# Loading the weights of a hybrid decoder layer in transfers of 1 MB instead of 512 KB

## The chip, the cores and the metric

The kernel runs on one core of a Trainium2 chip. The metric is the device time of one execution, in microseconds (us). The times shown are those of three executions and the median of them; the profile is of one further execution.

## The reference, cut to what matters

One layer of a decoder is computed for 512 prompt tokens and 64 sample tokens (576 in all), in float32. A combined projection feeds two recurrent groups (GLA and SSD), their outputs go through one output projection, and a feed-forward part with a short convolution follows.

```python
xn = _rmsnorm(x, p['n_mix_pre'])
proj = xn @ p['w_in']                      # 2048 -> q, k, v, g, lr, z, xbc, dt
o, S = _gla_chunked(q, k, v, lg, s_gla)    # 4 heads
y, h = _ssd_chunked(xs, dt, dt * A, Bm, Cm, h0)   # 16 heads
mix = concat([o_gla, y]) @ p['w_out']      # 2048 -> 2048
x = x + _rmsnorm(mix, p['n_mix_post'])
u = _rmsnorm(x, p['n_ffn_pre']) @ p['ffn_w_in']   # 2048 -> 11264
a, b = split(causal_dwconv(u))
x = x + _rmsnorm((silu(a) * b) @ p['ffn_w_out'], p['n_ffn_post'])   # 5632 -> 2048
```

## The kernel before, in words

All weights are laid out in DRAM as 386 units of 128 x 8 x 128 float32, 512 KB each, in the order in which TensorE uses them. Each unit passes through four engines:

- SyncE (SP) loads it into one of the two halves of the tile `raw` (`weights_in`, L350): unit 2i+j goes to `raw[:, j]`, once `lo_ready` says that GpSimd has finished with the unit that was there before. Its landing raises `raw_in[j]`.
- ScalarE (ACT) rounds it into one of four slots of `w_hi` (`weight_hi`, L431), once it has landed and TensorE is done with the unit four before it (`units_done`).
- GpSimd (POOL) subtracts the rounded part into the same slot of `w_lo` (`weight_lo`, L377) and raises `lo_ready`. This also frees the half of `raw`.
- TensorE (PE) multiplies: for each 128 x 128 piece three products (`w_hi` by `x_hi`, `w_hi` by `x_lo`, `w_lo` by `x_hi`; L923 and L926), 48 matmuls for a unit. It waits for `lo_ready` ahead of each unit.

The order on every engine is written out by hand, and every engine works through its own list in order. On ACT the calls of `weight_hi` stand between all its other work: activations, squares, roots, and the issue of the loads and stores on its own DMA queue. So an instruction of ACT, or a load that ACT issues, that stands behind a `weight_hi` can't start before the weights of that call have landed.

The stages, with the units that PE uses in them: the start, in which the input is split into `x_hi` and `x_lo` (units 0 to 3); the convolution channels (2 to 25); 32 tiles of the projection, with the two recurrences computed beside them in gaps (26 to 89); the output projection in two passes (90 to 105, with the end of the GLA group in `late`, and 106 to 121); and 22 blocks of the feed-forward part, each of 8 units up and 4 down (122 to 385). In the first feed-forward block PE can't yet run behind other work, as nothing is left to be done beside it.

Before the feed-forward part and at the start SP's list holds other loads: the input at the start (L343 to L348), and the kept outputs of the SSD group (L363 to L368), between the two calls of `weights_in`.

Of the kernel before, what the change touches and what calls it, by code (L numbers as in the profile page):

```python
# [108 lines left out]
def build(nc, xT, weights, vecs, ident_d, masks_d, gate2, sconv_in, fconv_in, fvec_d, gla_in,  # L109
# [4 lines left out]
    with ExitStack() as ctx:  # L114
        def sb(name, shape, dt=F32):
            return ctx.enter_context(nc.sbuf_tensor(name, shape, dt))

        def sem(name):
            return ctx.enter_context(nc.semaphore(name))


        raw = sb("raw", [P, 2, 8, P])
# [34 lines left out]
        def V(name, j=0, rows=P):  # L157
            return vec[0:rows, COL[name] + j:COL[name] + j + 1]
# [87 lines left out]
        raw_in = [sem("raw_in0"), sem("raw_in1")]  # L246
        hi_ready, lo_ready = sem("hi_ready"), sem("lo_ready")
# [92 lines left out]
        @block.sync  # L340
        def _(sp):

            sp.dma_start(xin[0], xT[0]).then_inc(x_in[0], 16)  # L343
            sp.dma_start(raw[:, 0], weights[0]).then_inc(raw_in[0], 16)
            sp.dma_start(xin[1], xT[1]).then_inc(x_in[1], 16)
            sp.dma_start(raw[:, 1], weights[1]).then_inc(raw_in[1], 16)
            for c in (2, 3):
                sp.dma_start(xin[c], xT[c]).then_inc(x_in[2], 16)  # L348

            def weights_in(start, stop):  # L350

                with sp.Fori(start, stop) as i:
                    for j in range(2):
                        sp.wait_ge(lo_ready, 2 * i + j - 1)
                        sp.dma_start(raw[:, j], weights[bass.ds(2 * i + j, 1)].rearrange("o p a b -> (o p) a b"))\
                            .then_inc(raw_in[j], 16)

            weights_in(1, (OUT_UNIT0 + 4) // 2)
            sp.wait_ge(y_kept, 32)
            for g in range(SG):  # L360
                sp.wait_ge(ylo_kept[g], 16)
            sp.wait_ge(units_done, OUT_UNIT0 - 1)
            for i in range(4):  # L363
                a, z = 2 * i, 2 * i + 2
                sp.dma_start(x_hi[:, a:z, :].bitcast(F32), y_spill[0, a:z].rearrange("n p t -> p n t"))\
                    .then_inc(yb_in[i], 16)
                sp.dma_start(x_lo[:, a:z, :].bitcast(F32), y_spill[1, a:z].rearrange("n p t -> p n t"))\
                    .then_inc(yb_in[i], 16)  # L368
            weights_in((OUT_UNIT0 + 4) // 2, UNITS // 2)
# [53 lines left out]

        @block.scalar
        def _(act):
            def weight_hi(unit, half_unit, slot, r, wait=True):

                act.wait_ge(raw_in[r], 16 * half_unit + 16)
                if wait:
                    act.wait_ge(units_done, unit - 3)  # L430
                nc.scalar.activation(w_hi[:, slot], raw[:, r], ACT.Copy).then_inc(hi_ready, 1)  # L431

            def two_hi(unit, half_unit, slot):
                weight_hi(unit, half_unit, slot, 0)
                weight_hi(unit + 1, half_unit, slot + 1, 1)

            def hi_for(tile, half):

                weight_hi(2 * tile + 4 + half, tile + 2, 2 * tile % 4 + half, half)
# [11 lines left out]
            for kt in range(KT):  # L451
                x = xin[kt // 4][:, kt % 4 * T:(kt % 4 + 1) * T]
                act.wait_ge(x_in[min(kt // 4, 2)], 32 if kt >= 8 else 16)
                nc.scalar.activation(x_hi[:, kt], x, ACT.Copy, scale=V("mix_pre", kt)).then_inc(x_hi_w, 1)
                if kt >= 4:
                    act.wait_ge(sq_used, kt // 2 - 1)
                nc.scalar.activation(xsq[kt % 4], x, ACT.Square).then_inc(sq_ready, 1)
                if kt == 3:
                    weight_hi(1, 0, 1, 1, wait=False)
                if kt == 7:  # L460
                    act.dma_start(masks_f, masks_d).then_inc(masks_in, 16)
                    weight_hi(2, 1, 2, 0, wait=False)
                if kt == 11:
                    weight_hi(3, 1, 3, 1, wait=False)
# [1677 lines left out]
```

## Time and profile before

| what | value |
|---|---|
| median of three executions | 2742.61 us (2741.91 to 2744.43) |
| the profiled execution | 2742.56 us, of which the span of the trace is 2740.8 us |
| mean granted TensorE clock of it | 0.993 |
| PE busy | 2684.0 us (98%) |
| POOL, ACT, DVE busy | 1047.9, 757.8, 1212.3 us |
| queue 1 (loads issued by SP) | 211.84 MB, 24.8% of the 16 DMA engines' span |

The span is what the trace covers; some 1.8 us of the execution lie around it. Busy shares are means over stages with different limits.

### The profile page before, as it was taken

To read this page: it belongs to the slowest core of one execution; us is meant where nothing else is said; L and a number is where in the kernel's file an instruction comes from. 1 tells how busy PE (TensorE), PEld (TensorE's weight loads), DVE (VectorE), ACT (ScalarE), POOL (GpSimd) and SP (SyncE) were. 2 spreads that over 40 slices of the span, in tenths; PEclk is the share of its full clock that TensorE was granted. 3 is DMA by queue.
4 is the path that set the end of the run, shared out by engine and by line. 5 is a ranking of instruction groups with operands and counts; after the bars stand their busy time and mean duration, and the time that the engine had idled before them with its cause. 6 is when DMAs were issued, how large, how long until landed. Compare 5 with 4: busy or idle time off the path is not lost.

```text
span 2740.8 us, 48461 instructions
## 1 busy us (share of the span) xinstructions
PE 2684.0 (98%) x20094; PEld 2651.5 (97%) x20094; DVE 1212.3 (44%) x1456; ACT 757.8 (28%) x1217; POOL 1047.9 (38%) x458
## 2 busy tenths in 40 slices
PE   8999999999999989999999999999999999999996
PEld 7999999999999989999999999999999999999996
DVE  6634544644126345543334334444334433444336
ACT  6332222423113234222222222222222222222222
POOL 3332222422223344434343433444334344344437
PEclk9999999999999989999999999999999999999998
DMA  5222245422353423222222222322222222232224
GB/s 175 79 90 87 80 157 209 174 62 75 137 185 103 147 78 120 85 85 78 77 87 83 78 92 77 93 85 85 78 77 85 85 78 90 81 93 85 79 79 169
DMA packets 84644, 277.02 MB, mean 101 GB/s; under 512 B 9072, under 2 KB 13808, under 8 KB 83584
## 3 DMA queue, kind: packets, MB, share of 16 engines
q1 hardware_dynamic: 58336, 211.84, 24.8%
q10 hardware_dynamic: 26144, 62.64, 6.4%
q8 instruction: 147, 2.41, 0.4%
q14 instruction: 17, 0.14, 0.0%
HBM read 242.79 MB, written 31.65 MB: 100 GB/s over the span
## 4 chain that ended last, share of the span: by engine, by line
PE 89%; issue 4%; POOL 3%; DVE 2%; DMA 1%; ACT 1%; POOLq 0%; ACTq 0%; SPq 0%; DVEq 0%
PE psum_proj L923 36%; PE psum_work L923 20%; PE psum_proj L926 18%; PE psum_work L926 10%; PE psum_work L1101 1%; POOL w_lo L377 1%; POOL arena L404 1%; POOL arena L421 1%; PE psum_work L1186 1%; DVE arena L1834 1%; PE psum_work L1072 1%; POOL arena L412 0%; PE psum_work L1172 0%; PE psum_work L1062 0%; DMA arena<-spill 0%
## 5 line engine op out<-in xcount | busy, mean ns | idle before, releaser
L377 POOL TENSOR_TENSOR w_lo<-raw,w_hi 128x1024 fp32r<-128x1024 f32 x386 | 975.1, 2536 | 1663.5 <-ACT w_hi L431 1663.5
L923 PE MATMUL psum_proj<-x_hi,w_hi 128*128 128x288 f32 (+2 forms) x3104 | 879.1, 302 | 17.5 <-DVE x_lo L1435 12.8
L923 PE MATMUL psum_proj<-x_lo,w_hi 128*128 128x288 f32 (+2 forms) x3104 | 883.9, 296 | 0.0
L926 PE MATMUL psum_proj<-x_hi,w_lo 128*128 128x288 f32 (+2 forms) x3104 | 662.9, 295 | 0.0
L431 ACT ACTIVATE w_hi<-raw 128x1024 fp32r<-128x1024 f32 x386 | 398.9, 1055 | 932.9 <-PE psum_proj L926 509.5
L923 PEld LDWEIGHTS psum_proj<-x_hi,w_hi 128*128 128x128 f32 x3104 | 585.6, 189 | 28.4 <-issue 21.0
L923 PEld LDWEIGHTS psum_proj<-x_lo,w_hi 128*128 128x128 f32 x3104 | 586.9, 189 | 3.6 <-issue 1.9
L926 PEld LDWEIGHTS psum_proj<-x_hi,w_lo 128*128 128x128 f32 x3104 | 512.6, 188 | 0.0
L923 PE MATMUL psum_work<-x_lo,w_hi 128*128 128x256 f32 (+1 forms) x1408 | 404.3, 295 | 0.0
L923 PE MATMUL psum_work<-x_hi,w_hi 128*128 128x256 f32 (+1 forms) x1408 | 383.7, 295 | 2.9 <-POOL w_lo L377 2.9
L926 PE MATMUL psum_work<-x_hi,w_lo 128*128 128x256 f32 (+1 forms) x1408 | 298.5, 293 | 0.0
L823 ACT ACTIVATE arena<-arena 128x592 f32<-128x592 f32 x88 | 78.1, 887 | 742.3 <-DVE arena L1908 742.3
L923 PEld LDWEIGHTS psum_work<-x_hi,w_hi 128*128 128x128 f32 x1408 | 265.9, 189 | 3.1 <-issue 3.1
L923 PEld LDWEIGHTS psum_work<-x_lo,w_hi 128*128 128x128 f32 x1408 | 266.0, 189 | 0.0
L926 PEld LDWEIGHTS psum_work<-x_hi,w_lo 128*128 128x128 f32 x1408 | 236.5, 188 | 0.0
L1906 DVE TENSOR_TENSOR arena<-psum_proj,rstd 128x512 f32<-128x512 f32 x44 | 30.4, 692 | 416.5 <-PE psum_proj L926 416.1
L923 PE MATMUL psum_work<-g_hi,w_hi 128*128 128x288 f32 x672 | 189.8, 296 | 0.0
L923 PE MATMUL psum_proj<-g_hi,w_hi 128*128 128x288 f32 x672 | 189.4, 296 | 0.0
L923 PE MATMUL psum_work<-g_lo,w_hi 128*128 128x288 f32 x672 | 189.4, 296 | 0.0
L923 PE MATMUL psum_proj<-g_lo,w_hi 128*128 128x288 f32 x672 | 189.2, 296 | 0.0
L1948 DVE TENSOR_TENSOR arena<-psum_proj,arena 128x576 f32<-128x576 f32 x168 | 125.5, 756 | 91.9 <-PE psum_proj L926 91.0
L1948 DVE TENSOR_TENSOR arena<-psum_work,arena 128x576 f32<-128x576 f32 x168 | 124.8, 753 | 75.8 <-PE psum_work L926 75.8
(304 smaller groups left out, 3190.8 us busy)
## 6 DMA issues: line engine op xcount, KB each, us to landing
raw<-in_weights_dram SPq DMA_DIRECT2D x386, 512.0 KB, 3.6
spill<-tail ACTq DMA_DIRECT2D x24, 288.0 KB, 2.1
arena<-in_xT_dram SPq DMA_DIRECT2D x4, 1152.0 KB, 10.4
y_spill<-arena ACTq DMA_DIRECT2D x4, 1152.0 KB, 11.0
h_spill<-arena ACTq DMA_DIRECT2D x4, 1152.0 KB, 4.6
x_hi<-h_spill ACTq DMA_DIRECT2D x1, 4608.0 KB, 17.7
out_yT_dram<-arena ACTq DMA_DIRECT2D x8, 576.0 KB, 3.4
arena<-in_ssdT_in_dram ACTq DMA_DIRECT2D x8, 512.0 KB, 5.4
```

The source lines that it names most:

```text
L377: nc.gpsimd.tensor_tensor(w_lo[:, slot], raw[:, r], w_hi[:, slot].bitcast(F32), ALU.subtract).then_inc(lo_ready, 1)
L404: nc.gpsimd.tensor_tensor(mixT[:, kt], mixT[:, kt], xres(kt), ALU.add).then_inc(h_w, 1)
L421: nc.gpsimd.tensor_tensor(a, a, cut(x_hi[:, kt].bitcast(F32), n), ALU.add).then_inc(y_wp, 1)
L431: nc.scalar.activation(w_hi[:, slot], raw[:, r], ACT.Copy).then_inc(hi_ready, 1)
L823: nc.scalar.activation(ftap[j % 2][:, 0:FCONVW], pd[:, 0:FCONVW], ACT.Identity, bias=fc[q][:, 4 * j + 3:4 * j + 4], scale=fc[q][:, 4 * j:4 ...
L923: nc.tensor.matmul(banks[:, n, 0:b - a], w_hi[:, slot, k], (hi, lo)[part][:, a:b], start=first and part == 0, stop=False)
L926: mm = nc.tensor.matmul(banks[:, n, 0:b - a], w_lo[:, slot, k], hi[:, a:b], start=False, stop=last)
L1072: mm = nc.tensor.matmul(work[:, j // 4, j % 4 * SN:(j % 4 + 1) * SN], xw[0:SMP, j * P:(j + 1) * P], Bm[:, b, j // 4, :], start=True, stop= ...
L1101: mm = nc.tensor.matmul(work[:, h, c * CH:(c + 1) * CH], k[:, at:at + CH], q[:, at:at + CH], start=True, stop=True)
L1186: mm = nc.tensor.matmul(work[:, 2 + h // 2, h % 2 * GV:(h % 2 + 1) * GV], kd_m[:, b % 2, h, :], v_tok[0:SMP, 4, h * GV:(h + 1) * GV], star ...
L1906: tt_op(pd[:, FC - 1:FC - 1 + SEQ].rearrange("p (n t) -> p n t", n=2), banks[:, :, 0:256], rstd[:, 0:SEQ].rearrange("p (n t) -> p n t", n= ...
L1948: tt_op(a, pair_of_banks(ffn_ring(d))[:, :, 0:HALF], a, ALU.add).then_inc(taken, 1)
```

## The change

SP loads two units with one transfer of 1 MB, into both halves of `raw`, when POOL has finished with both units that were there before (`lo_ready` at 2i). Before, the first half was loaded again as soon as POOL had finished with the first. All these transfers raise `raw_in[0]`; `raw_in[1]` is left for unit 1, which the start still loads by itself, as it does unit 0. ACT waits for the same count on `raw_in[0]` ahead of either unit of a pair.

```diff
             def weights_in(start, stop):
 
                 with sp.Fori(start, stop) as i:
-                    for j in range(2):
-                        sp.wait_ge(lo_ready, 2 * i + j - 1)
-                        sp.dma_start(raw[:, j], weights[bass.ds(2 * i + j, 1)].rearrange("o p a b -> (o p) a b"))\
-                            .then_inc(raw_in[j], 16)
+                    sp.wait_ge(lo_ready, 2 * i)
+                    sp.dma_start(raw[:], weights[bass.ds(2 * i, 2)].rearrange("o p a b -> p o a b"))\
+                        .then_inc(raw_in[0], 16)
...
-            def weight_hi(unit, half_unit, slot, r, wait=True):
-
-                act.wait_ge(raw_in[r], 16 * half_unit + 16)
+            def weight_hi(unit, half_unit, slot, r, wait=True, early=False):
+
+                act.wait_ge(raw_in[1 if early else 0], 16 * half_unit + 16)
...
                 if kt == 3:
-                    weight_hi(1, 0, 1, 1, wait=False)
+                    weight_hi(1, 0, 1, 1, wait=False, early=True)
```

## Rows read from the trace of the kernel before

**Rows 1.** The page's chain that ended last, shares by engine.
```profile
PE 89%; issue 4%; POOL 3%; DVE 2%; DMA 1%; ACT 1%; POOLq 0%; ACTq 0%; SPq 0%; DVEq 0%
```
**Rows 2.** PE's waits: in total, times, longest.
```profile
PE psum_work L923 <- POOL w_lo L377: 2.9, 1, 2.9
PE psum_proj L923 <- POOL w_lo L377: 2.8, 1, 2.8
```
**Rows 3.** DMA issues: count, KB each, median us to landing.
```profile
raw<-in_weights_dram SPq DMA_DIRECT2D x386, 512.0 KB, 3.6
arena<-spill ACTq DMA_DIRECT2D x1, 1024.0 KB, 5.1
```
**Rows 4.** Windows, feed-forward blocks: busy of PE, PEld, DVE, ACT, POOL; clock, DMA, GB/s.
```profile
1300.00:2600.00 1300.00, 1300.00 (x9819) 1300.00 (x9818) 526.63 (x651) 330.49 (x597) 523.92 (x206) 1.00 0.27 83
```
**Rows 5.** Timeline of POOL in one block: start, us, what, idle before.
```profile
1520.63 5.29 POOL L377 TENSOR_TENSOR w_lo<-raw,w_hi 128x1024 fp32r<-128x1024 f32 x2 [7.52 <-ACT w_hi L431]
```
**Rows 6.** Timeline of ACT in the same block.
```profile
1526.95 1.06 ACT L431 ACTIVATE w_hi<-raw 128x1024 fp32r<-128x1024 f32 x1 [4.77 <-DMA raw<-in_weights_dram]
...
1543.28 1.06 ACT L431 ACTIVATE w_hi<-raw 128x1024 fp32r<-128x1024 f32 x1 [5.39 <-PE psum_work L926]
```
**Rows 7.** Timeline of ACT, first feed-forward block.
```profile
1059.66 1.06 ACT L431 ACTIVATE w_hi<-raw 128x1024 fp32r<-128x1024 f32 x1 [5.64 <-DMA raw<-in_weights_dram]
1060.63 0.72 ACT L443 ACTIVATE rstd<-psum_work,vec 128x576 f32<-128x576 f32 x1
...
1087.36 1.07 ACT L431 ACTIVATE w_hi<-raw 128x1024 fp32r<-128x1024 f32 x1 [1.98 <-DMA raw<-in_weights_dram]
```
**Rows 8.** Timeline of POOL, the same stretch.
```profile
1077.87 5.62 POOL L377 TENSOR_TENSOR w_lo<-raw,w_hi 128x1024 fp32r<-128x1024 f32 x2 [14.66 <-ACT w_hi L431]
...
1106.22 5.59 POOL L377 TENSOR_TENSOR w_lo<-raw,w_hi 128x1024 fp32r<-128x1024 f32 x2 [15.32 <-ACT w_hi L431]
```
**Rows 9.** The chain that ended last, 815 to 880: start, us, what.
```profile
819.49 9.56 DMA arena<-spill
```
**Rows 10.** Timeline of ACT, end of the GLA group.
```profile
825.35 1.07 ACT L431 ACTIVATE w_hi<-raw 128x1024 fp32r<-128x1024 f32 x1 [3.70 <-PE psum_proj L926]
826.43 1.28 ACT L738 ACT_TABLE_LOAD   x1
829.07 4.06 ACT L738 ACTIVATE arena<-arena 128x4608 f32<-128x4608 f32 x1 [1.36 <-DMA arena<-spill]
```
**Rows 11.** The transfer into `raw` issued at 822.6.
```profile
L355 SPq DMA_DIRECT2D raw<-in_weights_dram x1: 332/332/332, 822.6 to 822.6; - x1
...
DMA to landing us min/median/max: 6.4/6.4/6.4
```
**Rows 12.** The transfer into `raw` issued at 474.8.
```profile
L355 SPq DMA_DIRECT2D raw<-in_weights_dram x1: 332/332/332, 474.8 to 474.8; - x1
...
DMA to landing us min/median/max: 5.0/5.0/5.0
```
**Rows 13.** Timeline of ACT, norm of the SSD group and gates.
```profile
479.10 1.06 ACT L431 ACTIVATE w_hi<-raw 128x1024 fp32r<-128x1024 f32 x1 [1.93 <-PE psum_proj L926]
...
493.15 0.73 ACT L551 ACTIVATE tail<-psum_work,vec 128x576 f32<-128x576 f32 x1
```
**Rows 14.** Timeline of PE, the same stretch, third gate.
```profile
494.24 1.23 PE L1084 MATMUL psum_work<-misc,tail 16*128 16x288 f32 x4
```
**Rows 15.** The chain that ended last, 470 to 530.
```profile
514.84 3.46 POOL w_lo L377
...
527.16 2.92 PE psum_work L1101 x24
```
**Rows 16.** Timeline of ACT, loads of the queries and keys.
```profile
514.34 4.41 ACTq L574 DMA_DIRECT2D arena<-spill  x2
```
**Rows 17.** Timeline of POOL, start.
```profile
14.57 2.81 POOL L377 TENSOR_TENSOR w_lo<-raw,w_hi 128x1024 fp32r<-128x1024 f32 x1 [3.55 <-ACT w_hi L431]
```
**Rows 18.** Timeline of ACT, start.
```profile
21.92 1.05 ACT L431 ACTIVATE w_hi<-raw 128x1024 fp32r<-128x1024 f32 x1
```

## The prediction

> **What bounds the kernel now.** I read the chain that ended last first: 89% of it is PE and none of it is SP's queue [rows 1]. So issuing fewer transfers is worth nothing in itself, and the change matters only where PE, or ACT and DVE work for which PE waits, comes to stand behind a later landing. Then PE's waits: it waits for `w_lo` twice in the whole run, 2.8 and 2.9 us [rows 2]. Then the landings [rows 3], one feed-forward block in the middle [rows 4 to 6], and the stretches in which ACT's list ties a landing to the chain: the first feed-forward block [rows 7, 8], the end of the GLA group [rows 9 to 11], the norm of the SSD group [rows 12 to 14], the loads of the queries and keys [rows 15, 16], and the start [rows 17, 18].
>
> **What moves.** The pair is issued when POOL has finished with the odd unit: the very moment at which the second of the two transfers went out before. So the second unit lands no earlier, unless 1 MB takes no longer than 512 KB did; the first lands later by a whole turn of the loop; and ACT can round the second only behind the first, 0.97 us later (the step from 1059.66 to 1060.63 [rows 7]). Nothing is queued on SP behind the wait but the next weights and, once, the kept SSD outputs, which wait for a later event. On ACT everything in its list is queued behind `weight_hi`.
>
> **How long 1 MB takes.** No row shows this transfer. 512 KB land after 3.6 us; the one load of 1024 KB, on the other queue and beside other loads, after 5.1 [rows 3]. The lower bound is 3.6 (the size costs nothing), the upper 7.2 (two singles in a row). I take 5.1, the row of the same size. So the second 512 KB cost 1.5 us, which I also add where a single transfer took longer because others ran beside it.
> The Trainium skill, page "DMA: Bandwidth & Descriptors", section "Anatomy of one DMA", fits a transfer as about 2.0 us plus its bytes over 436 GB/s, for the other way of issuing. By that 1 MB is estimated at 4.4 us, and the sum below would be some 4 us smaller.
>
> **The steady blocks: nothing.** Between 1300 and 2600 us PE is busy 1300 of 1300 us [rows 4]. The tightest place of a block is at 1526: two subtractions end at 1525.9 [rows 5], the pair lands at 1531.0, and the rounding seen at 1526.95 [rows 6] comes 4.1 us late. Its subtraction ends at 1531.0 + 1.06 + 2.65 = 1534.7. PE needs it at 1543.2: the rounding at 1543.28 is the third one behind it and waits for PE to finish the unit just before it [rows 6]. 8.5 us are left, and the ring of four `w_hi`/`w_lo` slots is what hides the transfer. It can't fall behind either: landing 5.1, rounding 1.1 and two subtractions 5.3 make 11.5 us a pair, and PE takes 1300 / 103 = 12.6 (206 subtractions in those windows [rows 4]). The convolution and output stages have the same ring and shorter lists on ACT. I cost all of these at nothing. If the cover is gone, that is the second rival.
>
> **First feed-forward block: 4.9.** Here ACT, DVE and POOL run one behind the other. ACT waits for the weights at 1059.66, and right behind them stands the root of the norm, at 1060.63 [rows 7]. From it DVE gets the reciprocal, the first tiles their taps, and only then does ACT round the next units: POOL waits 14.66 us for it before 1077.87 [rows 8], and PE for POOL. The same again: ACT waits for weights at 1087.36 [rows 7], behind them stand the gate, its product and the clearing of the accumulator, then the next rounding, and POOL waits 15.32 us before 1106.22 [rows 8]. These are PE's two waits for `w_lo` [rows 2]; both are over zero already, so nothing absorbs more. Each rounding comes (5.1 - 3.6) + 0.97 = 2.5 us later: 4.9 in all. Bounds: 2 x 0.97 = 1.9, and 9.1.
>
> **End of the GLA group: 3.1.** The chain runs through a load of ACT that is issued at 819.49 and lands at 829.05 [rows 9]; the SiLU starts at 829.07, behind a rounding (1.07) and a table load (1.28) that now run while it is awaited [rows 10]. The rounding's even unit had landed long before. Now it comes with the pair issued at 822.6. A single transfer took 6.4 us there, beside that load [rows 11], so the pair lands between 829.0 and 830.5, and the SiLU starts 2.35 us after that: 831.4 to 832.9, which is 2.3 to 3.8 us later. The DVE chain behind it sets PE, so this is paid. I take the middle, 3.1. With 7.2 for a pair it would be 5.9.
>
> **Norm of the SSD group: 1.9.** The transfer issued at 474.8 took 5.0 us [rows 12]; the pair lands at 481.3 and the rounding of 479.10 [rows 13] comes 2.2 us late, with the norm's root, and after it the gates, behind it. PE's third gate starts at 494.24 [rows 14] and needs the first gate's output, which ACT ends at 493.88 (493.15 + 0.73 [rows 13]): 0.36 us to spare, 1.9 lost. Bounds 0.3 and 3.9.
>
> **Queries and keys: 2.0.** POOL ends the odd unit at 514.84 [rows 15], so the pair lands at about 520.1, and the two loads of 1152 KB, issued from 514.34 and 4.4 us on [rows 16], stand behind the rounding on ACT. Both now go out at 520.2. Two of them take 5.1 + 2.5 x 1.5 = 8.9 us for 2304 KB, so PE's attention step, at 527.16 [rows 15], starts at 529.1. Bounds 0 and 4.
>
> **The start: 0.8.** POOL ends unit 1 at 17.4 [rows 17]; the pair lands at 22.6, and the rounding of 21.92 [rows 18] holds back the split of the input by 0.8. Bounds 0 and 2.9.
>
> The sum is 4.9 + 3.1 + 1.9 + 2.0 + 0.8 = 12.7 us. Against the profiled execution's own 2742.56 us it gives 2755.3, and that execution stands 0.05 us under the median. I say 2755. With 3.6 us for a pair the terms are 1.9, 2.3, 0.3, 0, 0: 2747.1. With 6.0, beyond which the loop itself is the limit, they are 6.7, 4.7, 2.8, 2.9, 1.7: 2761.4.
>
> **Rivals.**
> *A pair lands like a single one* (not slower): if the landing is latency and not bytes, only the second rounding and the lost cover at 829 remain, 2747. For it: most of the 3.6 us of a single may be fixed. Against it: 1024 KB took 5.1 [rows 3]. Each of the five places pays the transfer about once, the first block twice, so the loss passes 5.5 us from about 3.8 us a pair on.
> *The loop becomes the limit* (much slower): with no load running beside the rounding, a pair takes its landing plus 6.4 us, against PE's 12.6 [rows 4, 5]. Above 6.2 us a pair every further microsecond is paid up to 192 times: at 7.2, some 190 us, 2950. The Trainium skill, "Trainium Kernel Development and Optimization", section "Best Practices", asks for double buffering so that loads and compute overlap, which the change gives up; no row here shows a pair over 6.
> *Larger transfers relieve the other loads* (faster): the pairs go out at other moments, and a unit's 512 KB leave the way of the y stores at 506 and of other loads. They would gain what 512 KB cost, 1.5 us, once on the way to the attention step at 527.16 [rows 15]: 2741, which counts as no change. The page on DMA named above has a rule that 1 MiB or more a transfer is needed for three quarters of the peak; that would count for a kernel bound by its transfers, which this is not.
> *The pair is issued as two transfers after all* (the access pattern split): then both still go out together, each with 0.33 us of issue [rows 11], and the loss is that of the forecast within 2 us.
>
> **Chances.** The forecast, with the split pair: 0.73, from 2749 to 2762. A pair like a single one: 0.17, 2744 to 2748. The loop as limit, or a stretch more that I have missed: 0.07, above 2762. Relief: 0.03. 0.2% is 5.5 us, about what a measurement of this kernel can tell from no change. So slower 0.79, same 0.18, faster 0.03. The range is 2746 to 2762.
>
> **What would show it.** 192 transfers of 1024 KB (and two single ones at the start), landing after about 5 us. PE's two waits for `w_lo` at 5 us and 5 us. The SiLU of L738 released by the table load or the rounding, not by its load. A wait of PE at L1084, and a longer one at L1101. No wait of PE in the blocks after the first. The forecast is wrong if the landings stay under 4 us, if PE waits in the steady blocks, or if DVE makes up the delay at 830 before PE reaches 877.

## The result, and the profile after

The changed kernel takes 2771.8 us (median, 2771.7 to 2774.3), the kernel before in the same comparison 2742.3 us (2740.0 to 2744.4): ratio 1.0109, 95% interval 1.0094 to 1.0124, so 29.5 us slower. The forecast was 2755 with a range to 2762: right sign, less than half the size. The spans of the two profiled executions differ by 27.95 us (2768.7 and 2740.8), and the readings below add up to that.

The chain that ended last, by engine:

```profile
issue 70%; POOL 27%; POOLq 1%; PE 0%; DVE 0%; ACT 0%; DMA 0%; SPq 0%; ACTq 0%
```

It ran through PE before [rows 1]. Now it is followed back through POOL's last additions and all its subtractions, and most of it is time in which that list waited. It names a path that ended last, not one that costs: PE is still the busy engine (2694 us). The waits of PE tell more; in total, times, longest:

```profile
PE psum_work L1391 <- POOL arena L411: 5.1, 2, 2.7
...
PE psum_proj L922 <- POOL w_lo L376: 4.9, 1, 4.9
PE psum_work L922 <- POOL w_lo L376: 4.9, 1, 4.9
PE psum_work L1100 <- issue: 4.2, 1, 4.2
PE psum_work L955 <- DVE arena L1828: 4.1, 1, 4.1
...
PE psum_work L1083 <- ACT tail L550: 3.6, 1, 3.6
```

The two waits for `w_lo` went from 2.8 and 2.9 [rows 2] to 4.9 each, and the waits at the gates (L1083), the squares (L955) and the attention step (L1100) are new or longer. The DMA issues, with the landing in the last column, beside 3.6 for a single one [rows 3]:

```profile
raw<-in_weights_dram SPq DMA_DIRECT2D x192, 1024.0 KB, 5.0
```

Windows around these waits, and the steady stretch of [rows 4]: length, busy of PE, PEld, DVE, ACT, POOL; the granted clock as a share of 2.4 GHz; DMA share and GB/s.

```profile
495.00:505.00 10.00, 6.42 (x27) 4.82 (x25) 9.19 (x6) 6.30 (x10) 6.55 (x4) 0.83 0.32 129
531.00:542.00 11.00, 6.83 (x35) 6.63 (x35) 2.01 (x3) 0.37 (x1) 1.80 (x1) 0.69 1.03 390
851.00:860.00 9.00, 4.85 (x21) 4.09 (x21) 5.29 (x4) 4.53 (x5) 2.34 (x1) 0.81 0.37 117
1096.00:1105.00 9.00, 4.09 (x20) 3.89 (x19) 6.91 (x8) 4.16 (x9) 5.60 (x2) 0.81 0.00 1
1128.00:1140.00 12.00, 7.14 (x34) 6.94 (x34) 6.38 (x8) 4.17 (x9) 5.59 (x2) 0.72 0.22 66
1300.00:2600.00 1300.00, 1300.00 (x9820) 1300.00 (x9819) 517.06 (x649) 325.74 (x598) 530.04 (x204) 1.00 0.25 84
2728.00:2737.00 9.00, 6.26 (x39) 6.00 (x38) 2.13 (x7) 5.37 (x13) 6.61 (x9) 0.81 0.09 32
```

The steady blocks are as before: 1300 of 1300 us. ACT and POOL in one of them, as in [rows 5, 6]:

```profile
1556.63 2.01 ACT L430 ACTIVATE w_hi<-raw 128x1024 fp32r<-128x1024 f32 x2 [9.10 <-DMA raw<-in_weights_dram]
```

```profile
1557.77 5.29 POOL L376 TENSOR_TENSOR w_lo<-raw,w_hi 128x1024 fp32r<-128x1024 f32 x2 [6.48 <-ACT w_hi L430]
```

Both engines now wait there, ACT 9.1 us for the landing and POOL 6.5 us for ACT, and PE never does: the ring of four slots covers it. In every other window the clock is under 1: part of the window ran at 1.2 GHz, each time right behind the wait, or from within it. The table sets this beside the forecast. "Loss" is by how much more PE's following units start late, against the same units before; the stretches are those of the clock record.

| place | forecast | PE's wait, before and after | at 1.2 GHz behind it | loss |
|---|---|---|---|---|
| start | 0.8 | 0.9, 2.4 | 0, 3.4 | 2.0 |
| norm of the SSD group | 1.9 | 0, 3.6 | 0, 3.4 | 5.2 |
| queries and keys | 2.0 | 2.0, 4.2 | 0, 6.8 | 5.0 |
| end of the GLA group | 3.1 | 0, 4.1 | 0, 3.4 | 6.4 |
| first feed-forward block | 4.9 | 2.8 + 2.9, 4.9 + 4.9 | 3.4, 3.4 + 6.8 | 6.7 |
| end of the run | 0 | 1.3, 2.7 | 0, 3.4 | 2.6 |
| keys by tokens (L1129) | 0 | 1.1, 1.8 | none | 0.7 |
| load of an SSD state | 0 | 0.4, 0 | none | -0.6 |
| sum | 12.7 | +17.3 | +27.3 | 28.0 |

The waits alone grew by 17.3 us; the other 10.6 of 27.95 are not in any wait. Half of 27.3 us, what PE loses at half its clock, would be 13.7; but 2.6 us of the stretches lie inside the waits, which makes it 12.3. The 1.7 us between that and 10.6 are not settled.

This is the division in one execution. A second profiled execution of the changed kernel (the repeat below, beside the kernels with filling) lost 27.5 us in its trace, 16.6 in the waits and 10.9 beside them, but divided otherwise: 0.7 at the start, where no stretch followed, 6.1 at the norm, 2.8 for the keys, where a stretch of 3.4 us followed, and 5.5 in the first feed-forward block. So the sum holds, while a single place can differ by 1 to 2 us from one execution to the next. The 0.6 us won at the load of an SSD state is not clear of that: in the other kernels with pairs the same stretch is from 0.7 us faster to 0.8 us slower than before.

The first feed-forward block on ACT and on POOL, as in [rows 7, 8]:

```profile
1079.52 2.01 ACT L430 ACTIVATE w_hi<-raw 128x1024 fp32r<-128x1024 f32 x2 [7.78 <-DMA raw<-in_weights_dram]
1081.44 0.72 ACT L442 ACTIVATE rstd<-psum_work,vec 128x576 f32<-128x576 f32 x1
...
1109.48 2.02 ACT L430 ACTIVATE w_hi<-raw 128x1024 fp32r<-128x1024 f32 x2 [8.46 <-DMA raw<-in_weights_dram]
```

```profile
1098.65 5.60 POOL L376 TENSOR_TENSOR w_lo<-raw,w_hi 128x1024 fp32r<-128x1024 f32 x2 [13.23 <-ACT w_hi L430]
...
1130.55 5.59 POOL L376 TENSOR_TENSOR w_lo<-raw,w_hi 128x1024 fp32r<-128x1024 f32 x2 [14.71 <-ACT w_hi L430]
```

Both roundings now stand together behind one landing, and the root behind both. The end of the GLA group on ACT, as in [rows 10], and the pair it waits for, as in [rows 11]:

```profile
844.17 1.06 ACT L430 ACTIVATE w_hi<-raw 128x1024 fp32r<-128x1024 f32 x1 [10.22 <-DMA raw<-in_weights_dram]
845.25 1.28 ACT L737 ACT_TABLE_LOAD   x1
846.54 4.06 ACT L737 ACTIVATE arena<-arena 128x4608 f32<-128x4608 f32 x1
```

```profile
L354 SPq DMA_DIRECT2D raw<-in_weights_dram x1: 372/372/372, 834.9 to 834.9; - x1
...
DMA to landing us min/median/max: 9.2/9.2/9.2
```

The SiLU follows the table load without a pause: it no longer waits for its own load, but for the pair, which took 9.2 us beside it. With the shift of 12.3 us taken off it starts 5.2 us late, of which 4.1 reach PE. The loads of the queries and keys on ACT, as in [rows 16], behind their rounding:

```profile
526.65 1.07 ACT L430 ACTIVATE w_hi<-raw 128x1024 fp32r<-128x1024 f32 x1 [9.16 <-DMA raw<-in_weights_dram]
526.73 0.93 ACTq L573 DMA_DIRECT2D arena<-spill  x2
```

With the shift of 6.6 us that the trace has by then taken off, they go out at 520.2, as forecast.

The norm of the SSD group on ACT, DVE and POOL, as in [rows 13]:

```profile
482.32 1.06 ACT L430 ACTIVATE w_hi<-raw 128x1024 fp32r<-128x1024 f32 x1 [3.76 <-DMA raw<-in_weights_dram]
```

```profile
489.26 5.14 DVE L1768 SCALAR_TENSOR_TENSOR arena<-arena,vec 128x576 f32<-128x576 f32 x4
```

```profile
490.24 2.82 POOL L376 TENSOR_TENSOR w_lo<-raw,w_hi 128x1024 fp32r<-128x1024 f32 x1 [4.37 <-ACT w_hi L430]
```

The rounding came 1.8 us late once the 1.4 us that the whole trace had shifted by then are taken off; the forecast had 2.2. But then DVE's four products took 5.14 us, and POOL's subtraction now runs beside them. The same four before, and the third of them after:

```profile
486.04 3.01 DVE L1769 SCALAR_TENSOR_TENSOR arena<-arena,vec 128x576 f32<-128x576 f32 x4
```

```profile
490.73 2.95 DVE L1768 SCALAR_TENSOR_TENSOR arena<-arena,vec 128x576 f32<-128x576 f32 x1
```

The third alone took the additional time: it ends at 493.68, 0.6 us behind the subtraction, and the other three take about 0.8 us each as before. At the end of the run, POOL before and after:

```profile
2690.94 0.80 POOL L412 TENSOR_TENSOR arena<-arena 128x288 f32<-128x288 f32 x1
```

```profile
2713.05 4.75 POOL L376 TENSOR_TENSOR w_lo<-raw,w_hi 128x1024 fp32r<-128x1024 f32 x2 [6.22 <-ACT w_hi L430]
2717.76 0.81 POOL L411 TENSOR_TENSOR arena<-arena 128x288 f32<-128x288 f32 x1
```

The additions of the last squares stand behind the last subtraction on POOL; with the shift of 25.4 us taken off they begin 1.5 us later than before, and PE waits 1.4 us longer for them.

### The profile page after: what moved, and what is told of

It reads as the page before. It is cut to its first block, busy times and chain, and to the rows that moved or that the text cites. A ratio compares the mean times of both kernels' runs of the same rounds, so it can differ in the third digit from the quotient of the medians.

```text
span 2768.7 us, 47885 instructions
## 1 busy us (share of the span) xinstructions
PE 2694.3 (97%) x20094; PEld 2661.6 (96%) x20094; DVE 1229.8 (44%) x1456; ACT 752.7 (27%) x1217; POOL 1066.2 (39%) x458
## 4 chain that ended last, share of the span: by engine, by line
issue 70%; POOL 27%; POOLq 1%; PE 0%; DVE 0%; ACT 0%; DMA 0%; SPq 0%; ACTq 0%
POOL w_lo L376 26%; POOL arena L403 1%; POOL arena L420 1%; POOL arena L411 0%; DMA raw<-in_weights_dram 0%; POOLq L384 0%; POOLq L375 0%; ACT arena L556 0%; DVE arena L1768 0%; DVE arena L1765 0%; ACT w_hi L430 0%; PE psum_work L1083 0%; PE psum_proj L1375 0%; PE psum_proj L922 0%; DVE arena L2017 0%
## 5 line engine op out<-in xcount | busy, mean ns | idle before, releaser
L376 POOL TENSOR_TENSOR w_lo<-raw,w_hi 128x1024 fp32r<-128x1024 f32 x386 | 993.4, 2590 | 1668.8 <-ACT w_hi L430 1668.8
```

The costliest lines, as they stand in the source:

```text
L376: nc.gpsimd.tensor_tensor(w_lo[:, slot], raw[:, r], w_hi[:, slot].bitcast(F32), ALU.subtract).then_inc(lo_ready, 1)
```

## The experiments

Theory A: the whole loss lies at the places where ACT's list, or POOL's, ties a landing to PE; it is PE's longer waits plus the stretches at 1.2 GHz behind them. Rivals: a cost everywhere (B), the clock costs nothing on top of the waits (C), a stall that is only moved (D). All were run beside the kernel before.

**Where the loss lies.** Two kernels mix pairs and single transfers. In the first, `SINGLE` is `PLACES`; in the second it is all the others, and pair 0.

```diff
+PLACES = {0, 1, *range(30, 35), *range(49, 52), *range(63, 67), *range(190, 193)}
+SINGLE = PLACES
...
+                        if start in SINGLE:
+                            for j in range(2):
+                                sp.wait_ge(lo_ready, 2 * i + j - 1)
```

> 177 of the 192 pairs stay pairs; 15 pairs (units 2-3, 60-69, 98-103, 126-133, 380-385) are loaded by two single transfers again. Theory A (the whole loss lies at the places where ACT's list ties a landing to the path, and a pair costs nothing elsewhere): the loss is gone, 2742 to 2745 us. Rival B (pairs cost a little everywhere, by bursts on POOL or DMA): 177/192 of 29.5 us stay, about 2769 us.

> The converse: pairs at those places alone (14 of 192, with units 0 and 1 single as before), single transfers everywhere else. Theory A: the whole loss with few pairs, 2768 to 2773 us. Rival B: 14/192 of 29.5 us, about 2745 us.

The counts expected are off by one or two: 16 pairs lie at the places and 176 elsewhere. Measured: 176 pairs away from the places 2743.2 us beside 2740.1, ratio 1.0009 (1.0000 to 1.0018). The 16 pairs at the places 2768.3 us, ratio 1.0101 (1.0085 to 1.0116). The waits of PE in the first:

```profile
PE psum_work L943 <- POOL w_lo L389: 2.9, 1, 2.9
PE psum_proj L943 <- POOL w_lo L389: 2.3, 1, 2.3
```

They are about those of before, 2.9 and 2.3 us for 2.9 and 2.8. The 16 pairs at the places cost 28.2 us, the 176 others 3.1, with an interval from 0 to 4.9, where B asks for some 27. B is ruled out: all the loss, or nearly all, lies at the places.

**Size or wait.** Two transfers of 512 KB, both issued when both buffers are free:

```diff
-                        sp.wait_ge(lo_ready, 2 * i + j - 1)
+                        if j == 0:
+                            sp.wait_ge(lo_ready, 2 * i)
```

> Two transfers of 512 KB, each with its own semaphore, but both issued when both buffers are free. If the transfer's size is what costs (theory A in full): the even unit lands after 3.6 us instead of 5.0, the odd one after about 5, so the four places that hang on an even unit (start, SSD norm, queries and keys, end of the GLA group) get back 1.4 us each and perhaps a fall of the clock; 2760 to 2768 us. If the wait for both buffers alone costs: no change to the pair, 2771 us. If the form of the 1 MB transfer alone costs: 2742 to 2746 us.

Measured: 2758.0 us, ratio 1.0059 (1.0045 to 1.0073). In its trace the even unit lands after 3.56 us and the odd one 4.89 us after the first issue (medians of 192): as late as the 1 MB transfer. So here the amount asked for at once sets when the second half is there, and not the form of the transfer. The even unit lands 1.4 us earlier and is rounded before the odd one is there. In the trace this gives back 3.7 us in the first feed-forward block, 3.3 at the queries and keys, 2.6 at the end of the run (its wait is 1.3 us as before), 2.6 at the start and 1.4 at the end of the GLA group. At the norm the wait is shorter (2.6 us), but the stretch at 1.2 GHz behind it longer (10.2 us), and 7.3 us are lost there instead of 5.2. It is 2 us better than the expectation's best, which had not counted the first feed-forward block.

**What a wait costs.** The kernel before, with one wait in 18 steady blocks, where nothing else hangs on it; and the same with PE at work during the wait (`TINY` is 2; `WARM` is 0 in the first and 18 in the second).

```diff
+                sp.wait_ge(units_done, unit)
+                for _ in range(TINY):
+                    sp.dma_start(w_apart[:], vecs[:, 0:16]).then_inc(tick, 16)
+                    ticks += 16
+                    sp.wait_ge(tick, ticks)
...
+                    keep_warm(WARM, pair_of_banks(ring)[:, 0, 0:P])
+                    pe.wait_ge(tick, ticks)
```

> The kernel before, with one wait of PE added ahead of a block's first tile in 18 steady feed-forward blocks: two small loads one behind the other, issued by SP when PE has finished the unit before, and PE waits for the second. Nothing else hangs on them. This prices a wait by itself. Theory A (a wait of 4 to 5 us is followed by a stretch at 1.2 GHz which costs about as much as the 1.7 us of a stretch of 3.41): each wait costs its own length, 4 to 5 us, plus 1.7 or more: 18 x 6 to 7 = 108 to 125 us more than before. Rival C (the clock costs nothing on top): 18 x 4.5 = 72 to 90 us more.

> The same 18 waits, with 18 matmuls of 128 columns, whose results are not used, on PE ahead of each wait, so that PE works for some 3.8 us of it. The wait ends at the same moment. Theory A: no fall of the clock, 72 to 90 us more than before, some 30 us less than without them. Rival C: the same time as without them, within 5 us.

Measured: 2830.1 us (ratio 1.0331, 1.0315 to 1.0347) and 2813.2 us (1.0268, 1.0252 to 1.0284), beside 2741.7. The waits of the first, and the first of its blocks in windows, without and then with the matmuls:

```profile
PE psum_proj L940 <- issue: 60.4, 18, 3.5
```

```profile
1157.20:1160.90 3.70, 0.40 (x3) 0.43 (x4) 0.75 (x1) 1.26 (x3) 2.34 (x1) 1.00 0.05 4
1160.90:1164.30 3.40, 3.40 (x16) 3.40 (x15) 0.00 (x0) 0.00 (x0) 0.00 (x0) 0.51 0.70 252
```

```profile
1157.20:1160.90 3.70, 3.70 (x35) 3.70 (x35) 0.76 (x1) 1.27 (x3) 2.35 (x1) 1.00 0.05 4
1160.90:1164.30 3.40, 3.40 (x28) 3.40 (x28) 0.00 (x0) 0.00 (x0) 0.00 (x0) 1.00 0.71 246
```

In the same 3.4 us PE gets through 16 matmuls after an idle wait and through 28 after a busy one; both times it counts as fully busy. The waits are shorter than expected, 3.36 us each, 60.4 in all, and the loss of 88.4 us is therefore below A's range and within C's. It is the trace that tells the two apart: from block to block the 18 lost 87.1 us, 26.7 more than the waits. 14 of the 18 waits are followed by a stretch at 1.2 GHz (13 of 3.4 us, one of 6.8, together 51.2), and half of that is 25.6. A block whose wait was followed by a stretch of 3.4 us lost 5.0 to 5.3 us, one without 3.5 to 3.7. With the matmuls no stretch follows any of the 18; they took 4.0 us a block, so longer than the wait, and 18 times that is about the loss of 71.5 us. Although PE is held up longer in each block, the kernel is 16.9 us faster. C, which expected no difference beyond 5 us, is ruled out; A had expected some 30.

The Trainium skill, page "TensorE: Matmul & The Clock Gate", section "HAM oscillation — how this bites in real kernels", counts the price of the clock as half of the time spent at the lower one, on top of the waits. These runs agree: 26.7 us beside 25.6.

**The clock in the changed kernel itself.** The same filling, ahead of PE's six waits.

```diff
+                keep_warm(0 if n else WARM["end"], work[:, 1, 0:P])
                 pe.wait_ge(ysq_sum, (KT - 2) * (n + 1))
```

> The changed kernel with 14 to 19 matmuls of 128 columns, whose results are not used, ahead of PE's six lengthened waits (third gate, queries and keys, squares of the GLA group, first and third tile of the second feed-forward block, squares at the end); they take 2 to 4 us each and end before the wait does. Theory A (about 12 of the 29.5 us are PE at 1.2 GHz behind these waits): the clock stays at 2.4 GHz there and 8 to 13 us come back, 2759 to 2764 us. Rival C (the fall of the clock is hidden by later waits and costs nothing, the waits are all): 2770 to 2773 us. If they end after the waits, slower than 2772 us.

> The changed kernel with PE's six waits filled to their end with matmuls whose results are not used (15 to 30 each). With fewer of them, PE still waited 0.7 to 2.2 us at three of the six places and the clock fell there all the same. Theory A: now no fall at any of the six; what stays is the longer waits and a little for matmuls that end after them: 7 to 12 us less than the changed kernel beside it. Rival C (the falls cost nothing on top of the waits): no less than it, or more.

> The changed kernel once more, as the base for the two runs beside it: 1.0109 times the kernel before, within 0.15%, if the loss doesn't depend on the day; falls of the clock behind the same waits.

Measured: 2767.9 us, ratio 1.0090 (1.0077 to 1.0104), with the shorter filling (10 to 19 matmuls); 2770.6 us, 1.0116 (1.0101 to 1.0131), with the longer one; 2769.7 us, 1.0103 (1.0087 to 1.0118), for the changed kernel again. Both expectations of A were missed, and the longer filling's time is what C had expected. Windows of the longer filling, columns as above:

```profile
495.00:505.00 10.00, 10.00 (x71) 8.71 (x70) 8.75 (x6) 7.83 (x14) 6.56 (x4) 1.00 0.15 57
...
1130.00:1142.00 12.00, 12.00 (x102) 12.00 (x102) 7.77 (x9) 4.16 (x9) 5.64 (x2) 1.00 0.06 9
...
776.00:787.00 11.00, 10.02 (x33) 8.54 (x34) 2.80 (x6) 1.06 (x1) 2.34 (x1) 0.53 0.26 107
868.00:876.00 8.00, 6.39 (x23) 5.85 (x24) 7.93 (x5) 1.79 (x2) 0.89 (x1) 0.57 0.39 132
```

The falls at the six waits are gone, and the loss went down from 5.2 to 4.5 us at the norm, from 5.0 to 3.3 at the queries and keys, from 6.7 to 3.9 in the first feed-forward block and from 2.6 to 1.5 at the end: some 6 us, with the 1 to 2 us by which a place differs between executions. But two new stretches came. At 776 PE waits 1.5 us for a load of the kept SSD outputs and then runs at 1.2 GHz for 10.2 us (6.3 us lost); in both kernels with filling, the last of these eight loads landed 16.0 to 16.2 us after its issue, in all others after 13.4 to 14.0. And behind the squares of the GLA group PE waits 4.3 us at 865, with a fall, so that this place lost 9.9 us instead of 6.4. Why these loads and squares come late is not settled. So the clock's share of the loss is read from the trace by place, and that a wait costs it is shown by the 18 blocks; the total of this pair does not show it.

**The order on ACT.** What stood behind a rounding is put ahead of it, at four places of the changed kernel, and at the two in the first feed-forward block of the kernel before.

```diff
             weight_hi(FFN_UNIT0 + 5, FFN_UNIT0 // 2 + 2, 3, 1)
-            two_hi(FFN_UNIT0 + 6, FFN_UNIT0 // 2 + 3, 0)
             act.wait_ge(hsq_mm, KT)
             root(rstd[:], work[:, 0:2, 0:HALF], 1.0 / D, mroot)
+            two_hi(FFN_UNIT0 + 6, FFN_UNIT0 // 2 + 3, 0)
```

> The changed kernel, with the work that stood behind a rounding on ACT's list put ahead of it at the four places inside the run (the SSD norm's root, the loads of the queries and keys, the SiLU of the gate, and in the first feed-forward block the root and the second SiLU with its product). Theory A (the landing is paid only through what stands behind it on ACT): these terms of 5.2, 5.0, 6.5 and 6.7 us go, and with the last also what the kernel before loses there itself; the start, the keys and the end stay (some 5 us): 2738 to 2748 us. Rival D (the stall moves on: the rounding, now behind that work, makes PE wait for w_lo instead): 2755 us or more.

> The kernel before, with the two moves of the first feed-forward block alone (root ahead of the rounding of units 128 and 129, second SiLU and its product ahead of units 132 and 133). Theory A: PE's two waits for w_lo of 2.8 and 2.9 us go, with 1.7 us of 1.2 GHz behind the second: 5 to 8 us faster, ratio 0.997 to 0.998. Rival (DVE's chain, or a later landing, sets these waits and not ACT's order): within 2 us of before.

Measured: the changed kernel 2745.1 us, ratio 1.0013 (1.0004 to 1.0022); the kernel before 2735.8 us, ratio 0.9978 (0.9969 to 0.9987), which beats both. ACT in the latter, beside [rows 7]:

```profile
1051.31 1.06 ACT L431 ACTIVATE w_hi<-raw 128x1024 fp32r<-128x1024 f32 x1 [5.27 <-PE psum_proj L928]
1052.28 0.72 ACT L443 ACTIVATE rstd<-psum_work,vec 128x576 f32<-128x576 f32 x1
1052.90 1.05 ACT L431 ACTIVATE w_hi<-raw 128x1024 fp32r<-128x1024 f32 x1
1058.80 1.06 ACT L431 ACTIVATE w_hi<-raw 128x1024 fp32r<-128x1024 f32 x1 [4.85 <-DMA raw<-in_weights_dram]
```

The root starts at 1052.28 and no longer behind the landing at 1058.8; PE's two waits for `w_lo` and the stretch at 1.2 GHz behind them are gone from its trace. The changed kernel keeps the waits at the start, for the keys and at the end (3.1 us, with a stretch of 6.8 behind it), and one for `w_lo` of 2.0 us. D is ruled out but for that: at the four places no wait over 2.0 us is left. The changed kernel is still 9.3 us slower than the kernel before with the two moves, which is the fair comparison for them; by the traces the largest parts of it are 4.0 us at the end, 2.2 in the first feed-forward block, 1.7 at the end of the GLA group and 1.3 at the start.

**Two terms that the forecast lacked.** The changed kernel, with one subtraction moved on POOL and the last three pairs single.

```diff
-            for j in range(2):
-                weight_lo(4 * at_ynorm + 2 + j, 2 + j, j)
+            weight_lo(4 * at_ynorm + 2, 2, 0)
             for j in range(4):
                 pool.wait_ge(yhi, j + 1)
...
+            weight_lo(4 * at_ynorm + 3, 3, 1)
```

> The changed kernel with two of its terms undone: GpSimd subtracts unit 63 after the four subtractions of the SSD outputs and not ahead of them, and the last three pairs are loaded by single transfers. If DVE's four products (5.1 us instead of 3.0) are slowed by the subtraction that now runs beside them, they take 3.0 us again and PE's wait for the third gate shrinks from 3.6 to about 1.5 us; if not, it stays at 3.6. If the end is paid through GpSimd's last subtractions, PE's wait there is 1.3 us again instead of 2.7, and the clock doesn't fall. Both: 4 to 7 us less than the changed kernel beside it; neither: the same as it.

Measured: 2765.0 us, ratio 1.0088 (1.0074 to 1.0102). DVE, then POOL, then PE's waits:

```profile
489.00 3.01 DVE L1788 SCALAR_TENSOR_TENSOR arena<-arena,vec 128x576 f32<-128x576 f32 x4
```

```profile
493.93 6.56 POOL L406 TENSOR_TENSOR arena<-arena 128x576 f32<-128x576 f32 x4 [8.34 <-ACT arena L574]
500.45 2.93 POOL L388 TENSOR_TENSOR w_lo<-raw,w_hi 128x1024 fp32r<-128x1024 f32 x1
```

```profile
PE psum_work L1120 <- issue: 7.8, 1, 7.8
...
PE psum_work L1103 <- ACT tail L568: 1.6, 1, 1.6
```

With nothing beside them the four products take 3.01 us again and PE's wait for the third gate 1.6 instead of 3.6, with no fall. But a later subtraction frees the buffer pair later, and PE's wait for the queries and keys grew to 7.8: what was won at the norm (3.5 us) was lost there (3.4). The end's term is gone (wait 1.3, 2.6 us won). So the 4.7 us less than the changed kernel beside it lie in the expected range, but in part by luck, as one of the two gains did not last. The Trainium skill, page "SBUF — State Buffer", section "🔬 SBUF: two separate sides", says that DVE with two SBUF inputs and GpSimd hold a shared port one at a time and the other stops. The 5.14 against 3.01 us agree with it, and so does the third product, which ends 0.6 us behind the subtraction.

## Why the prediction fell short

- **The bound, and where the change matters**: right. PE stayed the limit, the steady blocks cost nothing, and each of the five places named did lose time; two were not named.
- **How long 1 MB takes**: 5.1 forecast, 5.0 measured. The estimate of 4.4 us that was worked out from the Trainium skill's page "DMA: Bandwidth & Descriptors" is too low here. The rivals "lands like a single one" and "the loop becomes the limit" are out, and relief was at most 0.6 us, at one load, which is not clear of what differs between executions.
- **The step that failed is the sum itself**: each term was taken as PE's wait, at its own length. The stretch at 1.2 GHz behind the wait had no term, and no bound. It is 10.6 of 27.95 us; the waits make the rest, 12.7 forecast and 4.6 that were mis-sized or missing. It could have been read: in the kernel before, the window 1109 to 1114 behind the second wait of [rows 2] stands at

```profile
1109.00:1114.00 5.00, 4.92 (x26) 4.95 (x27) 3.41 (x2) 1.06 (x1) 2.91 (x2) 0.66 0.57 149
```

  The range went from 3.6 to 6.0 us for a pair and was made of waits alone, so it had no room for this: the waits, 17.3 us, would have lain within it. (By the prediction's own rival the loop is the limit from 6.2 us on, not 6.0; this moves the top by 1 to 2 us.)
- **Terms that were mis-sized**: norm of the SSD group 3.6 us of wait for 1.9 (DVE beside POOL's subtraction, 2.1 us); end of the GLA group 4.1 for 3.1 (the pair took 9.2 us beside the load; 6.4 to 7.9 had been allowed; that 1.1 of the 5.2 us did not reach PE made the term look better than it was); start 1.5 for 0.8. The first feed-forward block's 4.1 for 4.9 and the queries' 2.2 for 2.0 were good.
- **Terms that were missing**: the end of the run, 1.4 us of wait (the list of POOL was not followed past its last subtraction), and the keys, 0.7, not traced further.

## What to carry to other kernels

A load that is merged with the next one is late by a turn of its buffer loop: look not at its queue but at what stands behind its first use on the engine that takes it, and put there what does not need it. Price a wait of a busy TensorE by what follows it too: here 5.1 us where a wait of 3.4 us was followed by a stretch at 1.2 GHz, and 3.6 where it was not. An instruction that is not on the path, here POOL's subtraction, can still lengthen one that is, when a change of order puts them side by side (5.14 us for 3.01).

## What the runs showed that was not expected

Waits of 3.2 to 3.5 us in 18 like blocks were followed by a stretch at 1.2 GHz 14 times and 4 times not. A wait of 2.8 us in the kernel before was not followed by one, the next of 2.9 us was, and so was one of 2.1 us for the queries and keys in the kernel with 176 pairs. Matmuls that filled a wait only in part (0.7 to 2.2 us were left) did not keep the clock up at three of six places; with the longer filling it fell at none of the six, though 1.5 us were left at one. Two transfers of 512 KB issued together are both there after 4.9 us, one of 1 MB after 5.0: in this kernel nothing was to be won by merging them.
